# The bf16 rounding of the retention state moved from VectorE to ScalarE

**Trace summary.** How to read it: one execution, slowest core, us unless ns; L and a number is a source line. 1 busy time by engine, 2 the same in 40 slices (tenths; PEclk the granted TensorE clock), 3 DMA queues, 4 the chain that set the end, 5 groups by cost and what they waited for, 6 DMA issues and landing times.

```text
span 305.2 us, 7052 instructions; the slowest of 8 cores (298.4 to 305.2 us)
## 1 busy us (share of the span) xinstructions
PE 270.8 (89%) x1734; PEld 132.2 (43%) x1734; DVE 188.9 (62%) x573; ACT 186.3 (61%) x355; POOL 174.4 (57%) x194
## 2 busy tenths in 40 slices
PE   1676989788897999999999999999999997999975
PEld 1523445334353545454545454444535353344431
DVE  1525445426697585858585859494949496567661
ACT  3835347985837666575758485757655569377630
POOL 2126754514983939393847474747474748566930
PEclk9995798999999999999999999999999999799997
DMA  6999999979988886989897958695755545244521
GB/s 178 279 333 311 289 317 325 222 134 294 290 173 216 206 131 204 140 183 168 145 192 158 191 133 215 110 205 135 174 98 128 93 121 100 79 124 138 148 96 69
DMA packets 62983, 55.30 MB, mean 181 GB/s; under 512 B 44288, under 2 KB 46432, under 8 KB 62944
## 3 DMA queue, kind: packets, MB, share of 16 engines
q1 hardware_dynamic: 61888, 53.80, 72.9%
q0 software_dynamic: 1056, 1.05, 2.4%
HBM read 37.14 MB, written 8.39 MB: 149 GB/s over the span
## 4 chain that ended last, share of the span: by engine, by line
PE 46%; DVE 19%; issue 12%; ACT 8%; SPq 5%; DMA 4%; POOL 4%; DVEq 1%; POOLq 0%; ACTq 0%
PE p_b L471 28%; PE p_b L683 7%; DMA s_rt<-rope 4%; DVE s_ys L1061 4%; PE p_b L483 4%; POOL s_Pbf L1245 3%; SPq L360 3%; PE p_b L551 3%; DVE s_bst L1050 3%; DVE s_par L1032 2%; DVE s_ssq L993 2%; DVE s_qkn L1003 2%; DVE s_xr L1091 2%; ACT s_w_in_bf L767 1%; DVE s_w_out_bf L966 1%
## 5 line engine op out<-in xcount | busy, mean ns | idle before, releaser
L471 PE MATMUL p_b<-s_w_in_bf,s_xT 128*128 128x512 bf16 (+1 forms) x688 | 152.2, 369 | 8.8 <-DVE s_qkn L1003 4.2
L471 PEld LDWEIGHTS p_b<-s_w_in_bf,s_xT 128*128 128x128 bf16 x688 | 63.8, 100 | 72.7 <-issue 20.5
L683 PE MATMUL p_b<-s_w_out_bf,s_mT 128*128 128x512 bf16 x256 | 61.5, 394 | 0.1
L1245 POOL TENSOR_TENSOR s_Pbf<-s_Pff,s_EBc 128x512 bf16<-128x512 f32 x32 | 39.9, 1268 | 26.2 <-ACT s_Pff L866 26.2
L1254 POOL TENSOR_TENSOR s_mixed<-s_ys,s_gates 128x512 bf16<-128x512 f32 x16 | 20.3, 1267 | 49.3 <-ACT s_gates L846 44.6
L866 ACT ACTIVATE s_Pff<-p_b,s_mtmp 128x512 f32<-128x512 f32 x54 | 35.3, 684 | 11.6 <-POOL s_Pbf L1245 11.1
L683 PEld LDWEIGHTS p_b<-s_w_out_bf,s_mT 128*128 128x128 bf16 x256 | 25.3, 101 | 32.9 <-issue 6.4
L1018 DVE TENSOR_TENSOR s_sT<-p_b,s_par 128x256 bf16<-128x256 f32 x32 | 12.1, 420 | 31.4 <-PE p_b L588 31.4
L1091 DVE TENSOR_TENSOR s_xr<-p_b,s_xr 128x512 f32<-128x512 f32 x32 | 22.0, 687 | 10.7 <-PE p_b L683 10.7
L1245 POOL TENSOR_TENSOR s_Pbf<-s_Pff,s_EBp 128x512 bf16<-128x512 f32 x22 | 27.8, 1284 | 0.0
L866 ACT ACT_TABLE_LOAD x11 | 14.1, 1283 | 19.5 <-PE p_b L551 19.5
(11 more groups left out here) (107 smaller groups left out, 380.8 us busy)
## 6 DMA issues: line engine op xcount, KB each, us to landing
s_xs<-x SPq DMA_DIRECT2D x16, 512.0 KB, 5.6
s_xr<-x SPq DMA_DIRECT2D x16, 512.0 KB, 6.5
out<-s_xr SPq DMA_DIRECT2D x32, 256.0 KB, 2.7
s_st<-w_in SPq DMA_DIRECT2D x9, 512.0 KB, 12.8
s_rt<-rope SPq DMA_DIRECT2D x16, 256.0 KB, 7.1
s_xr<-w_in SPq DMA_DIRECT2D x6, 512.0 KB, 14.8
s_w_out_bf<-w_in SPq DMA_DIRECT2D x4, 512.0 KB, 11.9
s_st<-w_out SPq DMA_DIRECT2D x4, 512.0 KB, 9.0
```

Source lines behind the costliest of these rows:

```text
L471: ins = pe.matmul(out[:, 0:n], xT[t % NXT][:, c, :], w_in_bf[:, c, c0:c0 + n], start=c == 0, stop=c == 7)
L683: ins = pe.matmul(b_out(t)[hf][:, :], mT[t % 2][:, c, :], w_out_bf[:, c, hf * 512:(hf + 1) * 512], start=first and c == chunks[0], stop=la ...
L1245: pool.tensor_tensor(Pbf[2 * g + which][:, :], p_buffer(t, which, g), EB[:, g * 4:(g + 1) * 4, :].rearrange("p h i -> p (h i)"), ALU.mult) ...
```

**Old kernel.**

| what | value |
|---|---|
| time, median of 3 runs (lowest to highest) | 305.41 us (304.2 to 305.72) |
| profiled execution: its time, and the span of its slowest core (core 4) | 306.78 us, 305.2 us |
| spans of the 8 cores | 298.4 to 305.2 us |
| busy on core 4: TensorE, VectorE, ScalarE, GpSimd | 270.8, 188.9, 186.3, 174.4 us |
| TensorE busy in 100 to 250 us | 147.55 of 150 us |
| TensorE busy in 250 to 305 us | 46.66 of 55 us |

**Reference program.**

```python
h = rms_norm(x, norm_w).astype(x.dtype)
rq, rk, rv, rg, sq, sk, sv, sg = jnp.split(einsum('bsd,de->bse', h, w_in), offsets, axis=-1)
ro = retention(rotary(rq), rotary(rk), rv)            # chunks of 128 tokens, 4 heads
mu, var = mean(ro), mean(square(ro - mu))             # per head
ro = (ro - mu) * rsqrt(var + GN_EPS) * ret_norm_w * silu(rg)
so = sliding_window_attention(rms_norm(sq), rms_norm(sk), sv, ...) * silu(sg)
x = x + einsum('bse,ed->bsd', concatenate([ro, so]), w_out)

# in retention, over the chunks n:
def step(state, kv_n):
    return chunk_decay * state + kv_n, state
_, prev = lax.scan(step, zeros, kv)
cross = einsum('bhnid,nbhde->bhnie', qc * xi, prev)
```

**Patch.** state_bf, two instructions of 64 partitions x 256 elements from float32 to bf16, leaves VectorE's list, where it stood between stats and sum_q, and goes into ScalarE's list behind gn_norm, as two activations with the function Copy. Its semaphore changes from v_Tb to a_Tb; ret_out waits for that, and update_state on VectorE now waits for the copy of the step before. The declarations of the semaphores, which only swap the name, are left out here.

```diff
@@ -606,7 +606,7 @@
             def ret_out(t):
                 pe.wait_ge(v_sT, 2 * t + 2)
                 if t > 0:
-                    pe.wait_ge(v_Tb, 2 * t)
+                    pe.wait_ge(a_Tb, 2 * t)
                 if t == TAIL:
                     pe.wait_ge(v_ms, 2 * t)
                 if t > TAIL:
@@ -865,6 +865,18 @@
                         act.wait_ge(g_p, n - 3)
                     act.activation(p_buffer(t, which, g), b_scores(t, which)[g][:, :], AF.Exp, bias=mtmp[:, 6:7],
                                    scale=1.0).then_inc(a_p, 1)
+
+            def state_bf(t):
+
+                if t == 0:
+                    act.wait_ge(g_set, 8)
+                if t > 0:
+                    act.wait_ge(p_pr, t)
+                for hh in range(2):
+                    act.wait_ge(v_T, 2 * t + hh + 1)
+                    lo = hh * 64
+                    act.activation(Tb[(t + 1) % 2][lo:lo + 64, :, hh * 128:(hh + 1) * 128],
+                                   Tst[lo:lo + 64, :, :], AF.Copy).then_inc(a_Tb, 1)
 
             def gn_norm(t):
                 act.wait_ge(v_ag, t + 1)
@@ -944,6 +956,8 @@
 
                     act.activation(warm[:, :], eps5[:, :], AF.Exp)
                 gn_norm(t)
+                if t + 1 < NT:
+                    state_bf(t)
                 if 0 < t < TAIL:
                     qk_norm(f)
                 if t < TAIL:
@@ -1023,6 +1037,7 @@
                 dve.wait_ge(p_kv, t + 1)
                 if t > 0:
                     dve.wait_ge(v_T, 2 * t)
+                    dve.wait_ge(a_Tb, 2 * t)
                 for hh in range(2):
                     lo = hh * 64
                     kv = B_KV[lo:lo + 64, :].rearrange("p (a e) -> p a e", a=2)[:, :, hh * 128:(hh + 1) * 128]
@@ -1030,17 +1045,6 @@
                         dve.tensor_copy(Tst[lo:lo + 64, :, :], kv).then_inc(v_T, 1)
                     else:
                         dve.tensor_tensor(Tst[lo:lo + 64, :, :], Tst[lo:lo + 64, :, :], kv, ALU.add).then_inc(v_T, 1)
-
-            def state_bf(t):
-                if t == 0:
-                    dve.wait_ge(g_set, 8)
-                if t > 0:
-                    dve.wait_ge(p_pr, t)
-                for hh in range(2):
-                    dve.wait_ge(v_T, 2 * t + hh + 1)
-                    lo = hh * 64
-                    dve.tensor_copy(Tb[(t + 1) % 2][lo:lo + 64, :, hh * 128:(hh + 1) * 128],
-                                    Tst[lo:lo + 64, :, :]).then_inc(v_Tb, 1)
 
             def stats(t):
                 dve.wait_ge(p_pr, t + 1)
@@ -1183,8 +1187,6 @@
                 stats(t)
                 if t == 0:
                     scale_qk(f)
-                if t + 1 < NT:
-                    state_bf(t)
                 if 0 < t < TAIL:
                     sum_q(f)
                     sum_k(f)
```

More of the change, by code:

```diff
@@ L267, in build_nc @@
         (a_sum, a_ln, a_rs, a_vb, a_sqq, a_sqk, a_vx, a_lnq, a_rq, a_qkT, a_gr, a_gs, a_qnT, a_p, a_lng, a_gn,
-         a_e, a_es, a_mT, a_cast, a_xn) = sems(
+         a_Tb, a_e, a_es, a_mT, a_cast, a_xn) = sems(
             "act_sum act_ln act_rs act_vb act_sqq act_sqk act_vext act_lnq act_rq act_qkT act_gr act_gs act_qnT "
-            "act_P act_lng act_gn act_E act_esink act_mT act_cast act_xn")
-        (v_set, v_ident, v_oh, v_rb, v_rbm, v_xT, v_rot, v_redq, v_redk, v_qn, v_kn, v_sT, v_T, v_Tb, v_bn, v_ag, v_y, v_den,
+            "act_P act_lng act_gn act_Tb act_E act_esink act_mT act_cast act_xn")
+        (v_set, v_ident, v_oh, v_rb, v_rbm, v_xT, v_rot, v_redq, v_redk, v_qn, v_kn, v_sT, v_T, v_bn, v_ag, v_y, v_den,
          v_rec, v_ms, v_ot, v_qkw, v_mt, v_kwq, v_ebc, v_ebp, v_cast) = sems(
-            "dve_set dve_ident dve_oh dve_rb dve_rbm dve_xT dve_rot dve_redq dve_redk dve_qn dve_kn dve_sT dve_T dve_Tb dve_bn "
+            "dve_set dve_ident dve_oh dve_rb dve_rbm dve_xT dve_rot dve_redq dve_redk dve_qn dve_kn dve_sT dve_T dve_bn "
             "dve_ag dve_y dve_den dve_rec dve_ms dve_ot dve_qkw dve_mt dve_kwq dve_EBc dve_EBp dve_cast")
```

**Forecast.** The prediction took TensorE to bound steps 1 to 11, almost full. From 305.4 us it subtracted 3.1, with 3 to 3.5 gained in waits and 0 to 0.3 lost in the tail, giving 302.3 us, range 300.2 to 305.0.

**After the run.** Run time went down by 1.1%.

| what | before | after |
|---|---|---|
| time, median (lowest to highest), 6 runs each | 305.42 us (304.2 to 307.19) | 301.81 us (300.29 to 304.33) |
| ratio after to before | | 0.9885, 95% interval 0.9836 to 0.9935 |
| profiled execution: its time, span of its slowest core | 306.78 us, 305.2 us (core 4) | 301.48 us, 299.9 us (core 3) |
| spans of the 8 cores | 298.4 to 305.2 us | 296.1 to 299.9 us |
| fastest core, its mean granted clock | 298.4 us, 1.000 | 296.1 us, 0.993 |

A forecast was written before the change was run, and what follows sets the result against it.

The forecast's parts named there:

- TensorE is almost full there: Steps 1 to 11: TensorE bounds the kernel, its remaining idle time being the wait at the head of a step.
- the wait of its next projection on scale_qk: Head of a step: proj_qk needs the bank that scale_qk frees, 4.2 us in ten waits.
- the casts' 1.58 us in step 6: VectorE between statistics and sums: without the two casts, 1.58 us in step 6, it sums q and k that much sooner.
- scale_qk 0.6 to 1.5 us sooner: VectorE, in a step: scale_qk starts 0.6 to 1.5 us earlier, more than the wait in an ordinary step.
- 3 to 3.5 us out of 4.2 us of waits: Ten TensorE waits at the heads of steps: 3 to 3.5 us of their 4.2 us counted as gained.
- The longest wait, 1.5 us: Longest of the ten TensorE waits, 1.5 us: the only one expected to stay in part.
- the exps about 0.8 us later: Tail, ScalarE: exps right behind gn_norm start about 0.8 us later, mostly hidden in the output projection; 0 to 0.3 us lost.
- The strongest way to the other side: Tail's three delayed exps cost 2.4 us in full, another wait replaces the removed one earlier: 307.8 us; slower overall 0.07.
- 0.4 us for each copy: ScalarE: each new activation takes 0.4 us, 0.8 us a step, fitting into its 1.77 us idle ahead of the norm.

**Why the prediction held, and what it had wrong.**

**The main cause.** The change saves time because VectorE's two casts of the retention state no longer run beside GpSimd's scaling of x; this is worth 0.52 us in each of eight steps, 4.2 us. Beside it one of the two took 1.10 to 1.26 us; alone, they take 0.25 and 0.29 us. With the casts left on VectorE in their old place and only GpSimd's scaling moved to another place in the step, the kernel took 301.59 us against 305.95 us before, and each of the eight steps from 2 to 9 took 15.29 us, exactly as with the change (15.81 before). With ScalarE rounding the state and two casts put back that nobody reads, those steps took 15.94 us, and step 10, where GpSimd doesn't scale x, 15.29 us.

The Trainium skill, page "SBUF — State Buffer", section "Who interferes with whom", says that VectorE and GpSimd share a pair of SBUF ports as an exclusive lock: whichever starts first holds it for its whole instruction, and the other blocks. By the same section of the Trainium skill a copy or a cast can take the pair when its operands meet certain conditions, a tensor_reduce on this chip does not, and ScalarE never waits. The traces agree: casts from SBUF took 1.50 us for two behind GpSimd's scaling, the reduction of q's squares 0.65 us, ScalarE's copies 0.41 to 0.42 us each throughout. Copies from PSUM took 0.56 us for two in the same place. The two engines also show it as one waiting for the other: before the change, when the first cast was short (0.25 to 0.27 us) GpSimd's scaling grew from 1.12 to 1.23 us or more and the second cast took 1.10 us; when the first cast took 1.25 us or more, the scaling stayed at 1.11 to 1.13 us. Their recorded starts lie within 0.02 us of each other there and do not tell which was first. With two casts put back on VectorE that nobody reads, GpSimd's start was recorded 0.05 to 0.11 us ahead, and the first cast was the long one in 57 of 64 steps.

**What bounds the middle.** The prediction said that TensorE is almost full there and that the wait of its next projection on scale_qk is what is left. That held: the eight steps went to 15.29 us, TensorE was busy without a gap from 100 to 220 us, and the wait is gone from them.

**Why VectorE was late.** The prediction took the casts' 1.58 us in step 6 as VectorE's work, and expected scale_qk 0.6 to 1.5 us sooner. It came 1.09 us sooner in that step (4.41 us behind the statistics at 163.50 us, in place of 5.50 behind those at 166.94), but the account was wrong. With the casts left where they were and only GpSimd's scaling moved, it came 4.53 us behind the statistics: 0.97 of the 1.09 us was the stretch. And with the state rounded by ScalarE and two spare copies that read PSUM, 0.56 us for both, put on VectorE in the casts' old place, the step stayed at 15.29 us: in these steps the work fits into slack, and only the stretch did not. Step 1 is the exception: VectorE also casts the output weights there, and no scaling of x ran beside the state's casts. It fell from 15.14 to 14.64 us with the change, to 14.97 us on the cores at full clock with only the scaling moved, and was 15.13 us with the spare PSUM copies. There the work itself cost most of the 0.50 us, as the prediction had it; the rest, 0.17 us, is again a stretch, as the first cast took 0.43 us beside GpSimd's scaling of output weights and 0.25 us with nothing beside it. The kernel before showed the cause in step 10, where the casts took 0.57 us and the projection did not wait; the reading of one step as typical of all missed it, and step 6 with its 1.58 us was not typical even of the eight steps, most of which had 1.39.

**The size of the gain.** It was put at 3 to 3.5 us out of 4.2 us of waits. The longest wait, 1.5 us, is in step 0, and stayed, and so did the 0.30 us of step 1; the eight others, 0.30 us each, went, 2.4 us by their row. The steps gave back more, 8 x 0.52 + 0.50 = 4.66 us. The 0.50 us of step 1 is in another wait, TensorE's for VectorE's residual, which fell from 1.71 to 1.08 us. The idle time of a row is counted from the end of the matmul before, which is modelled. In the steps that were freed the next projection starts 0.03 us behind the start of the last attention matmul (169.15 and 169.18 us), in step 6 before it was 0.49 us behind it (172.89 and 173.38): that wait cost 0.46 us and not 0.30. So this term was mis-sized, low by 1.2 to 1.7 us.

**What was not seen.** In step 0 ScalarE is the late engine. Its two copies stand ahead of the gates and push them back, and the mixing and TensorE's scores behind them. The timeline before, then after:

```profile
80.17 0.39 PE L551 MATMUL p_b<-s_qknT 64*128 64x512 bf16 x2 [0.41 <-DVE s_mixed L1084]
```

```profile
74.00 0.85 ACT L878 ACTIVATE s_Tb<-s_par 64x256 bf16<-64x256 f32 x2
...
79.26 0.39 PE L551 MATMUL p_b<-s_qknT 64*128 64x512 bf16 x2 [1.19 <-DVE s_mixed L1088]
```

TensorE's wait for the mixing went from 0.41 to 1.19 us, and step 0 from 16.08 to 16.87 us. The kernel with the casts left on VectorE and only the scaling moved stayed at 16.07 us; the one with ScalarE rounding up to step 9 and VectorE from there on had 16.86. The prediction had no term for this. It took back 0.79 of the 1.2 to 1.7 us of gain that the prediction had also missed, so it is partly luck that 302.3 us came so near to 301.81.

**The tail.** The prediction expected the exps about 0.8 us later and 0 to 0.3 us lost. The copies take 0.86 us there and the loss is 0.23 us: 0.18 from step 12 to 15, and 0.05 just ahead. With the tail's casts back on VectorE the three steps took 30.71 us in place of 30.88 on core 4. The strongest way to the other side, in which all of the delay came through to the attention, did not happen.

**ScalarE's price.** Estimated at 0.4 us for each copy from activations on 128 and 512 elements; measured 0.416 us. ScalarE had the room: in step 6 its norm of q and k started at 166.36 us, 2.86 us behind the statistics, where it had been 3.81 us.

**What to carry to other kernels.**

A busy bar may hold a wait: compare the length of one instruction between steps where another engine does and does not run beside it, before its time is put down as work. Here the instruction could as well have stayed, with GpSimd's neighbour moved, and the steps from 2 to 9 came out the same to 0.01 us. And look at the first step apart from the repeated one: the engine with room in the middle can be the late one at the start.

**What the runs showed of the hardware.**

A cast of 64 x 256 elements from float32 to bf16 within SBUF took 0.25 to 0.32 us on VectorE alone and up to 1.26 us while GpSimd scaled a float32 tile of 128 x 1024; a copy of 64 x 128 elements from PSUM that started in the same place stayed at 0.25 to 0.30 us. GpSimd paid as well: its scaling took 1.23 to 1.27 us where the first cast stayed short, 1.11 to 1.13 us where that cast was the one to stretch, and 1.12 us with no cast beside it.

In the tail a stretch at the lower of TensorE's two clock levels (1.2 in place of 2.4 GHz; granted clock 0.95 from step 12 to 15), on some cores, lengthened the steps 12 to 15 by 1.65 us, before the change and after it (32.35 us in place of 30.70 before). It fell on three of eight cores in the profiled execution before and on five after, the slowest core of each among them. The spans of these two cores, 305.2 and 299.9 us, differ by more than the change is worth because of what lies ahead of step 0: its statistics began at 72.57 us before, with a granted clock of 0.91 up to there, and at 70.87 us after, with 0.95. The step lengths are free of that.
